# Rounding a value-weight half at the end of the step before, instead of in the middle of its own step

## The edit

In the ScalarE program of the second block, step d no longer rounds value half d + 1 between the decay of step d and the copy of transposed weights. Step d rounds half d + 2 as its last act, after that copy; so half d + 1 has been rounded at the end of step d - 1, ahead of the copy of the finished value tile, the softmax and the decay of step d. The last rounding of this row (the first half of `w_o`) is done in step 6 and not in step 7. The number of instructions is the same, and the other engines' programs are unchanged.

```diff
                         values_out(d // 2 - 1)
                     soft(d)
                     sb_decay(d)
-                    if d >= 1:
-                        high_part(rings, 2 * QK_T + d + 1, 0, pairs)
                     if d >= 2:
                         move(d - 2)
+                    if d + 1 < 8:
+                        high_part(rings, 2 * QK_T + d + 2, 0, pairs)
                 values_out(3)
                 move(6)
                 act.drain()
```

## The computation

```python
proj = h @ w_in
dq, dk, dv, sq, sk, sv = jnp.split(proj, [s1, s2, s3, s4, s5], axis=-1)
...
for blk in range(S // Q_BLOCK):
    sc = jnp.einsum('bhmqd,bhmkd->bhmqk', dq[:, :, :, q0:kv_len], dk[:, :, :, :kv_len]).astype(jnp.float32) * scale
    sc = jnp.where(dist >= 0, sc - slopes * dist, -jnp.inf)
    p = jax.nn.softmax(sc, axis=-1)
    attn = p[:, :, 0] - lam * p[:, :, 1]
    diff_out.append(jnp.einsum('bhqk,bhkd->bhqd', attn.astype(dv.dtype), dv[:, :, :kv_len]))
    z = jnp.einsum('bgqd,bgkd->bgqk', sq[:, :, q0:kv_len], sk[:, :, :kv_len]).astype(jnp.float32) * scale
    log_fail = jnp.where(strict, jax.nn.log_sigmoid(-z), 0.0)
    log_later = lax.cumsum(log_fail, axis=3, reverse=True) - log_fail
    w = jnp.where(strict, jnp.exp(jax.nn.log_sigmoid(z) + log_later), 0.0)
    sb_out.append(jnp.einsum('bgqk,bgkd->bgqd', w.astype(sv.dtype), sv[:, :, :kv_len]))
```

## Where the time went without the edit

| | before |
|---|---|
| time, median of 3 runs | 3188.77 us (3187.99 to 3193.01) |
| profiled execution, its own time | 3187.45 us |
| its span | 3185.8 us |
| TensorE busy | 2967.7 us (93%) |
| VectorE busy | 1770.6 us (56%) |
| ScalarE busy | 1239.4 us (39%) |
| chain that ended last, TensorE / VectorE / transfers / ScalarE | 81% / 6% / 6% / 2% |

### One profiled run, no edit

The page is one execution under the profiler, slowest core; times in us unless marked ns, Lnnn a source line. Parts: engine busy times, 40 slices in busy tenths (PEclk is TensorE's granted clock), DMA queues, the critical chain, the costliest instruction groups (busy, mean ns, idle before and its releaser), DMA issues.

```text
span 3185.8 us, 50664 instructions
## 1 busy us (share of the span) xinstructions
PE 2967.7 (93%) x17885; PEld 2377.1 (75%) x17885; DVE 1770.6 (56%) x3470; ACT 1239.4 (39%) x2104; POOL 34.5 (1%) x77
## 2 busy tenths in 40 slices
PE   6987999796999888899999999998899999999998
PEld 4773444585344487899999888878699999988886
DVE  3633221553222255499699655555549969965555
ACT  0021111121111145444577544444444457754444
POOL 0000000000000010000000000001000000000000
PEclk9998999898999889999999999999999999999999
DMA  8755999644899632355433455543235543345553
GB/s 341 303 224 223 421 421 374 244 171 184 340 420 421 257 121 92 134 181 176 172 132 133 155 188 184 184 171 135 93 133 185 185 159 132 133 159 185 185 190 124
DMA packets 91714, 666.24 MB, mean 209 GB/s; under 512 B 10336, under 2 KB 10336, under 8 KB 10656
## 3 DMA queue, kind: packets, MB, share of 16 engines
q1 hardware_dynamic: 90864, 660.65, 54.2%
q0 software_dynamic: 544, 2.42, 0.2%
q10 hardware_dynamic: 144, 1.05, 0.1%
HBM read 663.03 MB, written 1.05 MB: 208 GB/s over the span
## 4 chain that ended last, share of the span: by engine, by line
PE 81%; DVE 6%; DMA 6%; ACT 2%; issue 2%; DVEq 1%; SPq 1%; ACTq 0%
PE acc L583 24%; PE lin L583 19%; PE duo L583 9%; PE lin L757 6%; PE lin L545 6%; DMA arena<-w_moe 5%; PE acc L1020 4%; PE duo L788 3%; PE duo L545 2%; PE acc L802 2%; PE acc L617 1%; PE duo L534 1%; DVE w_lo L1447 1%; DMA arena<-w_ada 1%; ACT w_hi L1071 1%
## 5 line engine op out<-in xcount | busy, mean ns | idle before, releaser
L1071 ACT ACTIVATE w_hi<-slot 128x1024 fp32r<-128x1024 f32 x608 | 642.2, 1058 | 572.5 <-PE acc L583 388.6
L1447 DVE TENSOR_TENSOR w_lo<-slot,w_hi 128x1024 fp32r<-128x1024 f32 x608 | 742.8, 1223 | 204.7 <-ACT w_hi L1071 194.4
L583 PE MATMUL acc<-w_hi,x_parts 128*128 128x512 f32 x2176 | 554.4, 397 | 3.3 <-ACT w_hi L1071 3.3
L583 PEld LDWEIGHTS acc<-w_hi,x_parts 128*128 128x128 f32 x2176 | 409.4, 188 | 103.1 <-ACT w_hi L1071 3.7
L583 PE MATMUL lin<-x_parts,w_hi 128*128 128x256 f32 x3392 | 452.8, 286 | 22.4 <-DVEq L1784 11.8
L583 PEld LDWEIGHTS lin<-x_parts,w_hi 128*128 128x128 f32 x3392 | 426.4, 191 | 24.0 <-issue 19.5
L583 PE MATMUL acc<-w_lo,x_parts 128*128 128x512 f32 x1088 | 299.0, 396 | 0.0
L1444 DVE TENSOR_TENSOR x_parts<-arena,x_parts 128x256 fp32r<-128x256 f32 x256 | 109.0, 426 | 320.8 <-ACT x_parts L1076 320.8
L583 PEld LDWEIGHTS acc<-w_lo,x_parts 128*128 128x128 f32 x1088 | 204.9, 188 | 50.0
L583 PE MATMUL lin<-x_parts,w_lo 128*128 128x256 f32 x1696 | 239.8, 283 | 0.8
L757 PE MATMUL lin<-arena 128*64 128x512 f32 x864 | 228.5, 605 | 10.9 <-DMA arena<-w_moe 8.0
(11 more groups left out here) (352 smaller groups left out, 3092.8 us busy)
## 6 DMA issues: line engine op xcount, KB each, us to landing
slot<-wstream SPq DMA_DIRECT2D x348, 1024.0 KB, 4.8
arena<-w_moe SPq DMA_DIRECT2D x162, 1024.0 KB, 21.2
slot<-w_moe SPq DMA_DIRECT2D x36, 1024.0 KB, 23.8
ada_home<-w_moe SPq DMA_DIRECT2D x36, 1024.0 KB, 21.8
arena<-w_ada SPq DMA_DIRECT2D x28, 1024.0 KB, 8.7
ada_home<-w_ada SPq DMA_DIRECT2D x20, 1024.0 KB, 7.6
xT<-x_in POOLq DMA_DIRECT2D x1, 1024.0 KB, 9.8
out<-xT ACTq DMA_DIRECT2D x1, 1024.0 KB, 3.9
```

The source lines that it names most:

```text
L583: return mm(out_, a, b, start=start, stop=stop)
L1071: last = A(w_hi[c % 2][:, :], slot[j % SLOTS][:, (c % 2) * HALF:(c % 2 + 1) * HALF], ACT.Copy)
L1447: TT(w_lo[c % 2][:, :], slot[j % SLOTS][:, (c % 2) * HALF:(c % 2 + 1) * HALF], w_hi[c % 2][:, :].bitcast(F32), ALU.subtract).then_inc(slot ...
```

## Timing with the edit

| | before | after |
|---|---|---|
| time, median | 3188.77 us (3187.16 to 3193.01, 5 runs) | 3172.34 us (3170.16 to 3173.51, 5 runs) |
| profiled span | 3185.8 us | 3170.7 us |
| attention stage, first scaling of scores to the table load of the logarithms, layer 1 | 47.41 us | 39.25 us |
| the same, layer 2 | 46.69 us | 39.61 us |
| step, mean of the five from third to eighth scaling, layer 1 / layer 2 | 6.28 / 6.13 us | 4.50 / 4.53 us |

In the profiled executions the two attention stages give 8.16 and 7.08 us, 15.24 together, and the spans differ by 15.1: the gain is in the stage where the change acts.

What follows compares the result with a forecast made beforehand. The prediction took TensorE to limit the attention steps after the change, at about 5.0 us each. Saving 0.9 us in about six steps, some 5 us per layer, 10 us over two layers, gave 3179 us, range 3174 to 3185.

Steps and rivals of the forecast that it cites:

- where the chain ran and who limits afterwards: Second block's attention stage: chain through VectorE's scores, ScalarE's softmax, decay and rounding, VectorE's remainder; afterwards TensorE limits, about 5.0 us a step.
- 0.9 us in each of about six steps, some 5 us per layer: Attention stage, second block: saving from VectorE's next scores starting earlier; loop runs twice, 10 us in all.
- The step before: Attention stage before the change: 5.94 us, from one scaling of scores at 1200.56 to the next at 1206.50.
- The step after: Attention stage after the change: about 5.0 us, TensorE's 4.6 us plus about 0.4 us for handing over.
- That allowance: Attention steps after the change: about 0.4 us for handing over to ScalarE between halves.
- The way to the other side: Attention stage: rounding's wait for TensorE holds back softmax, each step 0.5 us longer, 3196 us; slower by over 0.2%: 0.04.

## Afterwards

### Why the prediction was right in direction and too small

**The main cause.** In the kernel before, ScalarE rounded a weight half behind the softmax and the decay of the same step (1.8 to 2.0 us). In the even steps, in which ScalarE first copies out a finished value tile, this closed a loop through three engines: TensorE ends the tile; ScalarE copies it out, then does softmax and decay, then rounds; VectorE takes the remainder, and only then scales the next scores and finds the maxima that TensorE waits for ahead of later scores. TensorE stood 3.4 us in each layer for those maxima, and 2.5 us more at the end of the loop for a copy of transposed attention weights that came late by the same order of work. With the rounding ahead of softmax and decay both waits are gone, TensorE is busy for 97% of the five steps and not 88% (layer 1), and the steps, from one scaling to the next, fall from 6.28 and 6.13 us (the two layers) to 4.50 and 4.53 us. The measured time fell by 16.4 us, from 3188.77 to 3172.34.

**It is the even steps.** With the three even roundings of a layer alone brought forward the kernel took 3172.25 us, the whole gain within the noise; with the four odd ones alone 3185.72 us. With all of them put first in their own step, still behind the copy of the value tile, it took 3171.92 us, so what had to be passed is softmax and decay, not the copy.

**Right: where the chain ran and who limits afterwards.** The prediction put the rounding on a chain round ScalarE and VectorE, named TensorE as the limit afterwards, and expected nothing to take the gain back. VectorE's waits in front of its remainders fell from 10.9 to 2.1 us in the five steps of layer 1, TensorE's scores follow without idle time, and what each layer gained up to the table load of the logarithms, 8.16 and 7.08 us, is kept: 15.1 us at the end of the span.

**Wrong: the size, in the term "0.9 us in each of about six steps, some 5 us per layer".** The term went by VectorE's step, from one scaling of scores to the next: 5.94 us before, 5.0 us after. The five steps between the third and the eighth scaling saved 1.78 us each in layer 1 and 1.60 us in layer 2. Both numbers were off:

- The step before was taken as 5.94 us, from one row. The five steps of layer 1 lasted 7.60, 5.20, 5.94, 5.94 and 6.71 us, 6.28 in the mean. The longest is the first even one: ScalarE stood 4.52 us for the end of the value tile before its copy, and the rounding stood behind all that. It fell to 4.03 us.
- The step after was taken as 5.0 us, that is TensorE's 4.6 us and 0.4 us for handing over between TensorE and ScalarE. That allowance was not needed. TensorE now goes from scores to scores in 4.60 us (13.81 us for three steps), and VectorE, which draws ahead of it, makes its steps in 4.50 us. ScalarE does wait for TensorE in front of its rounding (0.95 to 1.45 us in these steps of layer 1), but TensorE waited for ScalarE only once in them, 0.47 us.

In layer 1 that is 0.34 us (6.28 - 5.94), 0.50 us (5.0 - 4.50) and the forecast 0.94 us: 1.78 us.

VectorE's rows alone do not say where the limiting engine won its time. On TensorE, the three steps that had stood for maxima took 17.37 us from scores to scores in layer 1 and now take 13.81: 3.56 us less, 1.19 a step. From there to the transposes of the seventh step it took 16.10 us and now takes 11.66: 4.44 us less, with the wait of 2.49 us that is gone. What is ahead and behind adds 0.16, which makes the 8.16 us. In layer 2 the two stretches give 3.59 and 3.66 us. The forecast had no term for that wait at the end of the loop.

The term also treated every step as having the same loop. The runs show a pair of steps as the unit: an odd step that is shortened is waited away in the even one (with only the odd roundings early, the even steps took 7.60, 7.01 and 8.32 us and TensorE still stood 1.07 and 1.82 us), and an odd step that stays long costs next to nothing once the even ones are short.

**The way to the other side** that was named, ScalarE's wait for TensorE holding up the softmax, did happen, as those 0.95 to 1.45 us, but cost no time that shows: TensorE has no wait in these steps that goes back to it. Where such a wait does hold up something that TensorE needs, it costs: with the rounding ahead of the copy of the transposed weights, TensorE waited 3.1 us in each layer for that copy, against 0.8 with the whole change, and the kernel took 3178.28 us: 10.2 us of gain was left.

The Trainium skill, in the page "Perfetto Trace Analysis", section "Optimization Strategy", says to find the gaps on the engine to be optimised and what ends them. The traces agree: 3.4 us of TensorE's gaps ended by VectorE's maxima in each layer lead to the cause, while the busy shares over the whole span (93% for TensorE before and after) show none of it.

**What is left open.** That the slower clock described below belongs to the gaps was only read from traces; no run changed the gaps and nothing else. The last of the five steps took 6.71 us in layer 1, where the clock had fallen, and 5.95 us in layer 2, where it had not, so an estimate from these rows puts it at 0.8 of the 8.16 us of layer 1.

### What to carry to other kernels

Where several engines go round in a loop, find the turn at which the loop closes (here the even step, in which ScalarE waits for TensorE's finished tile) and take work of other strands out from between that wait and what the next engine needs; the same work in the other turn cost next to nothing here. Size such a loop on the engine that limits, over the turns after which it repeats (two steps here) and on to the end of the stage, since turns differ; and do not add an allowance for handing over that no row shows. When an operation with a wait is moved forward on an engine that works in order, look at what now stands behind its wait: it is free only if no engine that limits waits for that.

### What the runs showed of the hardware

TensorE's granted clock fell in the middle of one step of before, in layer 1. After idle times of 1.07, 0.97 and 1.32 us ahead of its scores, step after step, the sixteen matmuls with a rounded half took 3.58 us, where they took 2.17 us in a step with a granted clock of 1.00:

```profile
1209.55 3.58 PE L583 MATMUL lin<-w_hi,x_parts 128*128 128x256 f32 x16
```

The granted clock of that step was 0.78, a mix of 2.4 and 1.2 GHz, and 0.94 in the next. After the change the five steps have a granted clock of 1.00. In layer 2 of before nearly the same idle times were there (1.07, 1.01 and 1.29 us), and the clock stayed at 1.00, with 7.08 us gained all the same; so the clock is a part of what layer 1 gained, and not the cause. The Trainium skill, page "TensorE: Matmul & The Clock Gate", section "HAM oscillation — how this bites in real kernels", tells of a kernel that falls back to the lower clock in every turn of its loop, behind long waits for transfers. No run here shows that pattern: behind these shorter waits for VectorE the clock fell in one step of layer 1 and part of the next, and in none of these steps of layer 2.

Behind the steps of layer 1, the stretch from the table load to the end of the product of attention weights with values had a granted clock of 0.75 where it had 0.60 (6.83 us where it took 8.02 us), and the first tile of the query projection further on paid nearly as much back: 0.67 where it had 0.77, 8.43 us for work of 7.52 us.
